# The first two weight tiles after each norm: one output group after the other, or four output groups for each part of h

## The chip, the cores and the metric

One Trainium2 chip; the program runs on one of its cores. The metric is the device time of one launch in microseconds (us), the median of several runs. TensorE (PE, its weight loads PEld) multiplies, VectorE (DVE) and ScalarE (ACT) do the rest, GpSimd (POOL) and SyncE (SP) only start transfers here.

## The reference, cut to what matters

Two transformer stacks of two layers each, on 256 tokens of width 1024, in float32. A layer of the first stack is FFN, mixer, FFN, a layer of the second mixer, FFN. Each of these ten starts with a norm, whose result h is multiplied with weights:

```
h = rms_norm(x, g) * (1 + scale) + shift             # stack 1; stack 2: rmsnorm(x, g)
ffn:    y = (silu(h @ w_gate) * (h @ w_up)) @ w_down # 1024 -> 2816 -> 1024
mixer:  proj = h @ w_in                              # queries, keys, values, gates
        three attention branches, merged by gates, then @ w_out
x = x + ...                                          # residual, then the next norm
```

So there are ten norms in all: six stand ahead of an FFN and four ahead of a mixer.

## The kernel before, in words

**Layout.** Everything is kept transposed: x, h and the results have features on the 128 partitions and the 256 tokens along the row. h has eight parts of 128 features, `h[k]`, k = 0 to 7. Weights come in tiles of 1 MB (128 x 2048 float32) in the order of use, through a ring of three slots. Each float32 number is multiplied as a high and a low part: ACT copies the tile into `whi` (L920), DVE subtracts to get `wlo` (L1346), and `blocks` (L367 to L376) does three matmuls for each 128x128 block: hhi with whi, hlo with whi, hhi with wlo. A gate, up or projection tile has 256 output features, so two output groups (chunks) of 128; each group sums over eight parts of h. That makes 8 x 3 = 24 matmuls a group, 48 a tile and 96 for two tiles. Each output group has half a PSUM bank, the first tile bank 4, the second bank 5.

**The norm.** For each part k, DVE scales x (L1410 or L1415), ACT makes the high part (L979), DVE the low part (L1419 with a shift, L1417 without) and counts `h_ready`. PE waits for `h_ready` part by part in the first output group of the first tile only (`fresh_h` in `features`, L394); the other three groups run afterwards with all of h there.

**The ring.** A slot of `whi` and `wlo` is written again when PE has counted `tile_used` for the tile in it. PE counts that at the last matmul of a tile. With tiles numbered from 0 in each stage, the split of tile 3 waits for tile 0, that of tile 4 for tile 1. Tiles 0 and 1 are split before the norm (DVE's program has both ahead of `normed`), tile 2 right after it. Each engine runs its own program in order, and the splits are written at fixed places in it (`tile_done`). In an FFN that is:

```
ACT  gate_up():  tile_done()        # split high of tile 2, then wait for tile 0
                 silu(bank 4)       # L1093
                 tile_done(False)   # split high of tile 3 (waits for tile 0)
DVE  gate_up():  tile_done(False)   # split low of tile 2
                 tile_done()        # split low of tile 3, then wait for tile 1
                 tt(a32, sil, bank 5, mult)   # L1622, counts gu_free
PE   gate_up():  wait gu_free       # from the second call on: banks 4 and 5 are read
```

PE calls `gate_up` twice at the start of an FFN, without a `down` between them, so the second call waits for the product that DVE makes of the first. In the FFN's later turns a `down` tile stands between two calls.

**The mixers.** PE does tile 0 and tile 1 by `project`, then `rotate` of the first result (L441), which needs ACT's copy out of bank 4 (L949), then tile 2, and so on. `rotate` waits for DVE's `rope` of the rotation before (L1445 to L1448); DVE's program splits the next tile ahead of each rope.

Of the kernel before, what the change touches and what calls it, by code (L numbers as in the profile page):

```python
# [29 lines left out]
P = 128  # L30
S = 256
D = 1024
KD = D // P
# [122 lines left out]
def build(nc, w, ada, xin, cin, posin, const_in, block1_in, par1_in, block2_in, norms2_in, out):  # L156
    ctx = ExitStack()
    with ctx:
        def sb(name, shape, dt=F32):
            return ctx.enter_context(nc.sbuf_tensor(name, [P] + list(shape), dt))  # L160
# [3 lines left out]
        whi = sb("whi", [RING, TW], F32R)  # L164
        wlo = sb("wlo", [RING, TW], F32R)
        x = sb("x", [KD, S])
        hhi = sb("hhi", [KD, S], F32R)
        hlo = sb("hlo", [KD, S], F32R)
# [8 lines left out]
        set_a = sb("set_a", [20, S])  # L177
# [28 lines left out]
        ps = ctx.enter_context(nc.psum_tensor("ps", [P, 8, 512], F32))  # L206
# [5 lines left out]
        def c1(name):  # L212
            a, b = BLOCK1[name]
            return blk[:, a:b]

        def c2(name):
            a, b = BLOCK2[name]
            return blk[:, a:b]
# [143 lines left out]
        def _(pe):  # L362
            T = Tally(pe, sems)
            mm = nc.tensor.matmul
            free6 = [None]
            fresh_h = [False]

            def blocks(out_ap, pairs, start=True, stop=True, skip=False):

                last = None  # L370
                for i, (sh, sl, mh, ml) in enumerate(pairs):
                    first, end = i == 0, i == len(pairs) - 1
                    mm(out_ap, sh, mh, start=start and first, stop=False, skip_group_check=skip)  # L373
                    mm(out_ap, sh, ml, start=False, stop=False, skip_group_check=skip)  # L374
                    last = mm(out_ap, sl, mh, start=False, stop=stop and end, skip_group_check=skip)  # L375
                return last  # L376

            def tile():
                slot = T.n["lo_ready"] % RING
                pe.wait_ge(*T.next("lo_ready"))  # L380
                return slot

            def wait_bank6():
                if free6[0]:
                    pe.wait_ge(*T.nth(*free6[0]))

            def open_fill():
                k = T.n["fills"]
                T.n["fills"] += 1
                if k >= 2:  # L390
                    pe.wait_ge(*T.nth("pj_out", k - 1))
                return 4 + k % 2

            def features(bank, slot, width=256, nk=KD, chunks=2):  # L394
                for i in range(chunks):
                    if fresh_h[0] and i == 0:
                        for k in range(KD):
                            pe.wait_ge(*T.next("h_ready"))
                            blocks(ps[:, bank, 0:S],
                                   [(whi[:, slot, k * width:k * width + P], wlo[:, slot, k * width:k * width + P],  # L400
                                     hhi[:, k, :], hlo[:, k, :])], start=(k == 0), stop=(k == KD - 1))
                        fresh_h[0] = False
                        continue
                    last = blocks(ps[:, bank, i * S:(i + 1) * S],
                                  [(whi[:, slot, k * width + i * P:k * width + (i + 1) * P],
                                    wlo[:, slot, k * width + i * P:k * width + (i + 1) * P],
                                    hhi[:, k, :], hlo[:, k, :]) for k in range(nk)])
                return last

            def tokens(bank, slot):  # L410
                for t in range(2):
                    last = blocks(ps[:, bank, t * S:(t + 1) * S],
                                  [(hhi[:, k, t * P:(t + 1) * P], hlo[:, k, t * P:(t + 1) * P],
                                    whi[:, slot, k * S:(k + 1) * S], wlo[:, slot, k * S:(k + 1) * S])
                                   for k in range(KD)])
                return last

            def project(kind):
                slot = tile()
                bank = open_fill()  # L420
                last = features(bank, slot) if kind == "features" else tokens(bank, slot)
                last.then_inc(*T.counts("tile_used"))
# [13 lines left out]
            def rotate(perm, src, out_ap):  # L436
                wait_bank6()
                k = T.n["rot_ready"]
                if k >= 1:
                    pe.wait_ge(*T.nth("rope_done", k))  # L440
                mm(out_ap, perm, src, start=True, stop=True).then_inc(*T.counts("rot_ready"))  # L441
                free6[0] = ("rope_done", T.n["rot_ready"])
# [139 lines left out]
                    last.then_inc(*T.counts("tile_used"))  # L582


            def gate_up():
                if T.n["g_chunks"] >= 1:
                    pe.wait_ge(*T.nth("gu_free", T.n["g_chunks"]))
                T.n["g_chunks"] += 1
                for bank in (4, 5):
                    slot = tile()  # L590
                    features(bank, slot).then_inc(*T.counts("tile_used"))
# [10 lines left out]
                last.then_inc(*T.counts("tile_used"))  # L602

            def ffn():
                gate_up()
                gate_up()
                down(0, first=True)
                with T.loop((NJ - 3) // 2, FFN_BODY):
                    for parity in (1, 0):
                        gate_up()  # L610
                        down(parity)
                gate_up()
                down(1)
                down(0, end=True)
# [3 lines left out]
            pe.wait_ge(s_blk1, 32)  # L618
            mean()
            with T.loop(DEPTH, LAYER1):  # L620
                fresh_h[0] = True
                ffn()
                mean()
                mean()
                fresh_h[0] = True

                free6[0] = None
                for i in range(4):
                    project("features")
                    if i:  # L630
                        pe.wait_ge(*T.nth("pj_out", T.n["fills"] - 1))
                        rotate(c1("perm_moba"), set_a[:, 2 * i - 2:2 * i, :], ps[:, 6, :])
                project("tokens")
                pe.wait_ge(*T.nth("pj_out", T.n["fills"] - 1))
                rotate(c1("perm_moba"), set_a[:, 6:8, :], ps[:, 6, :])
# [105 lines left out]
                free6[0] = None  # L741
                mean()
                mean()
                fresh_h[0] = True
                ffn()
                mean()
                mean()


            with T.loop(DEPTH, LAYER2) as layer:  # L750
                fresh_h[0] = True
                pe.wait_ge(s_blk2, layer * 16 + 16)
                free6[0] = None
                project("features")
                project("features")
                pe.wait_ge(*T.nth("pj_out", T.n["fills"] - 1))
                rotate(c2("perm_half"), set_a[:, 0:2, :], ps[:, 6, :])
                project("features")
# [2 lines left out]
                for i in range(2):  # L761
                    slot = tile()
# [4 lines left out]
                slot = tile()  # L767
# [11 lines left out]
                for kind in range(2):  # L779
                    pe.wait_ge(*T.next("xb_ready"))  # L780
                    bank = open_fill()
                    for i in range(2):
                        slot = tile()
                        last = blocks(ps[:, bank, 0:S],
                                      [(smallhi[:, (8 * i + k) * 30:(8 * i + k) * 30 + P],
                                        smalllo[:, (8 * i + k) * 30:(8 * i + k) * 30 + P],
                                        whi[:, slot, k * S:(k + 1) * S], wlo[:, slot, k * S:(k + 1) * S])
                                       for k in range(8)], start=(i == 0), stop=(i == 1))
# [27 lines left out]
                for h in range(HEADS):  # L816
                    a = HD * (h % 2)
                    for t in range(2):
                        col = (h - h % 2 + t) * N_CMP
                        last = mm(ps[:, 6 + h % 2, col:col + N_CMP], set_a[a:a + HD, h // 2, t * P:(t + 1) * P],  # L820
                                  kcT[a:a + HD, (h // 4) * N_CMP:(h // 4 + 1) * N_CMP], start=True, stop=True)
# [3 lines left out]
                for h in range(HEADS):  # L825
                    for t in range(2):
                        i = 2 * h + t
                        last = nc.tensor.transpose(ps[0:N_CMP, i // 4, (i % 4) * P:(i % 4 + 1) * P],
                                                   cmpl[:, i * N_CMP:(i + 1) * N_CMP], ident)
# [44 lines left out]
                for i in range(2):  # L874
# [3 lines left out]
                    for j in range(2):  # L878
                        last = mm(stat[:, j, :], c2("inv128"), sq_od[:, 2 * i + j, :], start=True, stop=True)
# [4 lines left out]
                for g in range(4):  # L884
                    for n in range(2):
                        last = mm(ps[:, g // 2, (g % 2) * S + n * P:(g % 2) * S + (n + 1) * P],
                                  vg[:, n, g * P:(g + 1) * P], c2("sgu_wT")[:, g * P:(g + 1) * P],
                                  start=True, stop=True)
# [11 lines left out]
                wait_bank6()  # L900
                free6[0] = None
                mean()
                fresh_h[0] = True
                ffn()
                mean()

# [1245 lines left out]
```

## Time and profile before

| | us |
|---|---|
| median of 3 runs | 2727.73 |
| lowest, highest | 2720.71, 2728.78 |
| span of the profiled execution | 2717.5 |
| PE busy in it | 2463.6 (91%) |
| DVE busy | 1571.8 (58%) |
| ACT busy | 1146.0 (42%) |

The span is the time from the first to the last instruction that the profiler saw, in one execution; the median is that of the launches as a whole, and is 10.2 us above the span. The profile gives no other time for its own execution. The rows that are used stand further down, in numbered groups.

### The profile page before, as it was taken

To read this page: it belongs to the slowest core of one execution; us is meant where nothing else is said; L and a number is where in the kernel's file an instruction comes from. 1 tells how busy PE (TensorE), PEld (TensorE's weight loads), DVE (VectorE), ACT (ScalarE), POOL (GpSimd) and SP (SyncE) were. 2 spreads that over 40 slices of the span, in tenths; PEclk is the share of its full clock that TensorE was granted. 3 is DMA by queue.
4 is the path that set the end of the run, shared out by engine and by line. 5 is a ranking of instruction groups with operands and counts; after the bars stand their busy time and mean duration, and the time that the engine had idled before them with its cause. 6 is when DMAs were issued, how large, how long until landed. Compare 5 with 4: busy or idle time off the path is not lost.

```text
span 2717.5 us, 47325 instructions
## 1 busy us (share of the span) xinstructions
PE 2463.6 (91%) x18492; PEld 2313.8 (85%) x18492; DVE 1571.8 (58%) x2246; ACT 1146.0 (42%) x1442; POOL 73.0 (3%) x141
## 2 busy tenths in 40 slices
PE   3998989979979989899799988989899889988998
PEld 2997978879979988778799886779899876888998
DVE  6776666555667766666554455455544555545544
ACT  3334455443334334564343344354433443454332
POOL 0100000000000000000000000000000000000000
PEclk8998989989999999999999988889999988989999
DMA  7774544435647763544345433134445331334452
GB/s 300 276 274 174 185 163 168 161 130 207 244 170 247 274 237 140 181 160 156 140 156 185 170 114 119 64 124 171 155 179 179 139 140 63 125 128 151 171 185 93
DMA packets 74149, 461.65 MB, mean 170 GB/s; under 512 B 8272, under 2 KB 8416, under 8 KB 27648
## 3 DMA queue, kind: packets, MB, share of 16 engines
q1 hardware_dynamic: 53424, 384.33, 39.5%
q0 software_dynamic: 19120, 70.43, 7.2%
q10 hardware_dynamic: 1440, 4.62, 0.4%
q8 instruction: 112, 1.84, 0.3%
q14 instruction: 53, 0.43, 0.0%
HBM read 458.30 MB, written 1.05 MB: 169 GB/s over the span
## 4 chain that ended last, share of the span: by engine, by line
PE 85%; DVE 6%; ACT 4%; issue 3%; DMA 1%; DVEq 1%; ACTq 0%; SPq 0%
PE ps L373 25%; PE ps L374 24%; PE ps L375 24%; PE ps L430 2%; PE ps L490 1%; PE ps L441 1%; PE ps L457 1%; DMA set_a<-in_ada 1%; ACT whi L920 1%; PE ps L470 1%; DVE wlo L1346 1%; PE ps L456 1%; DVE x L1431 1%; PE ps L491 1%; PE ps L849 0%
## 5 line engine op out<-in xcount | busy, mean ns | idle before, releaser
L373 PE MATMUL ps<-hhi,whi 128*128 128x256 f32 x3792 | 1113.7, 294 | 65.5 <-DVE hlo L1419 32.2
L1346 DVE TENSOR_TENSOR wlo<-raw,whi 128x2048 fp32r<-128x2048 f32 x360 | 824.3, 2291 | 551.8 <-ACT whi L920 544.8
L374 PE MATMUL ps<-hlo,whi 128*128 128x256 f32 x3792 | 1088.9, 287 | 0.0
L375 PE MATMUL ps<-hhi,wlo 128*128 128x256 f32 x3792 | 1087.7, 287 | 0.0
L920 ACT ACTIVATE whi<-raw 128x2048 fp32r<-128x2048 f32 x360 | 687.8, 1910 | 529.6 <-PE ps L375 526.4
L373 PEld LDWEIGHTS ps<-hhi,whi 128*128 128x128 f32 x3792 | 741.8, 196 | 94.7 <-DVE hlo L1419 38.2
L374 PEld LDWEIGHTS ps<-hlo,whi 128*128 128x128 f32 x3792 | 744.5, 196 | 4.6 <-issue 4.4
L375 PEld LDWEIGHTS ps<-hhi,wlo 128*128 128x128 f32 x3792 | 743.2, 196 | 0.0
L373 PE MATMUL ps<-yhi,whi 128*128 128x256 f32 x1440 | 409.0, 284 | 0.0
L374 PE MATMUL ps<-ylo,whi 128*128 128x256 f32 x1440 | 407.8, 283 | 0.0
L375 PE MATMUL ps<-yhi,wlo 128*128 128x256 f32 x1440 | 407.8, 283 | 0.0
L373 PEld LDWEIGHTS ps<-yhi,whi 128*128 128x128 f32 x1440 | 276.6, 192 | 1.6 <-issue 1.3
L374 PEld LDWEIGHTS ps<-ylo,whi 128*128 128x128 f32 x1440 | 276.7, 192 | 0.0
L375 PEld LDWEIGHTS ps<-yhi,wlo 128*128 128x128 f32 x1440 | 276.6, 192 | 0.0
L1371 DVE CUSTOM_DVE_ANT_0 adat<-adat,cact 128x1024 f32<-128x1024 f32 x128 | 155.5, 1220 | 6.0 <-issue 4.5
L1093 ACT ACTIVATE ff<-ps 128x512 f32<-128x512 f32 x66 | 39.4, 597 | 247.3 <-PE ps L375 247.3
L430 PE MATMUL ps<-set_a,const 128*128 128x256 f32 x136 | 48.1, 514 | 97.3 <-DVE set_a L1399 97.3
L430 PEld LDWEIGHTS ps<-set_a,const 128*128 128x128 f32 x136 | 32.5, 254 | 108.6 <-DVE set_a L1399 70.1
L993 ACT ACTIVATE bufB<-bufA,nmax 128x128 f32<-128x128 f32 (+1 forms) x160 | 71.1, 447 | 85.6 <-DVE nmax L1462 52.5
L1054 ACT ACTIVATE ff<-ps,gate_b 128x256 f32<-128x256 f32 x96 | 40.2, 470 | 153.6 <-PE ps L375 153.6
L1945 POOL DMA_DIRECT2D adat<-in_ada x126 | 66.5, 528 | 1160.5 <-DVE adac L1371 590.6
L373 PE MATMUL ps<-whi,hhi 128*128 128x256 f32 x320 | 94.6, 296 | 0.0
(237 smaller groups left out, 2153.0 us busy)
## 6 DMA issues: line engine op xcount, KB each, us to landing
raw<-in_w SPq DMA_DIRECT2D x360, 1024.0 KB, 4.8
adat<-in_ada POOLq DMA_DIRECT2D x128, 512.0 KB, 4.8
raw<-in_ada SPq DMA_DIRECT2D x4, 512.0 KB, 11.4
blk<-in_block POOLq DMA_DIRECT2D x2, 990.5 KB, 5.0
set_a<-in_ada SPq DMA_DIRECT2D x3, 512.0 KB, 25.1
raw<-in_ada ACTq DMA_DIRECT2D x2, 512.0 KB, 11.9
set_b<-in_ada ACTq DMA_DIRECT2D x2, 512.0 KB, 17.6
x<-in_x SPq DMA_DIRECT2D x1, 1024.0 KB, 18.7
```

What stands on the lines that cost most here:

```text
L373: mm(out_ap, sh, mh, start=start and first, stop=False, skip_group_check=skip)
L374: mm(out_ap, sh, ml, start=False, stop=False, skip_group_check=skip)
L375: last = mm(out_ap, sl, mh, start=False, stop=stop and end, skip_group_check=skip)
L430: last = mm(stat[:, 0, :], c("inv1024"), sq[:, i // 2 * 4 + i % 2, :], start=(i == 0), stop=(i == 3))
L441: mm(out_ap, perm, src, start=True, stop=True).then_inc(*T.counts("rot_ready"))
L920: A(whi[:, slot, :], raw[:, slot, :], ACT.Copy).then_inc(*T.counts("hi_ready"))
L993: last = A(bufB[:, u % 2, a:b], bufA[:, u % 2, a:b], ACT.Exp, bias=nmax[:, u % 2, i:i + 1], scale=-1.0, accum_out=esum[:, u % 2, i:i + 1])
L1054: last = A(gs[:, 2 * i + j, :], bank[:, j * S:(j + 1) * S], ACT.Identity if later else ACT.Tanh, scale=0.5, bias=columns[:, j:j + 1])
L1093: A(sil, ps[:, 4, :].rearrange("p (c s) -> p c s", c=2), ACT.Silu)\
L1346: tt(wlo[:, slot, :], raw[:, slot, :], whi[:, slot, :].bitcast(F32), ALU.subtract)\
L1371: nc.vector.tensor_tensor_reduce(adat[:, slot, :], adat[:, slot, :], cact[:, :], 1.0, 0.0, ALU.mult, ALU.add, out_ap).then_inc(*T.counts(" ...
L1945: g.dma_start(adat[:, i, :], ada[bass.ds(turn * 2 + (18 + i), 1), :, :] .rearrange("a p n -> p (a n)")).then_inc(sems[f"ada_full{i}"], 16)
```

## The change

`features` loses its special case. A new `features_abreast` does the first two tiles after a norm together: for each part k of h, as it arrives, it does the two output groups of the first tile and the two of the second (12 matmuls), and then goes to the next part. PSUM is used as before (banks 4 and 5). The first tile's `tile_used` is counted at part 7, six matmuls before the end of the pair. It is called in the first `gate_up` of each FFN and for the first two projections of each mixer, so after all ten norms. The programs of ACT, DVE, POOL and SP are the same as before.

```
+            def features_abreast():
+                slots = [tile()]
+                for k in range(KD):
+                    pe.wait_ge(*T.next("h_ready"))
+                    for j in range(2):
+                        if k == 0 and j == 1:
+                            slots.append(tile())
+                        for i in range(2):
+                            col = k * 256 + i * P
+                            last = blocks(ps[:, 4 + j, i * S:(i + 1) * S],
+                                          [(whi[:, slots[j], col:col + P], wlo[:, slots[j], col:col + P],
+                                            hhi[:, k, :], hlo[:, k, :])],
+                                          start=(k == i == 0), stop=(k == KD - 1), skip=True)
+                        if k == KD - 1:
+                            last.then_inc(*T.counts("tile_used"))
...
             def features(bank, slot, width=256, nk=KD, chunks=2):
                 for i in range(chunks):
-                    if fresh_h[0] and i == 0:
-                        for k in range(KD):
-                            pe.wait_ge(*T.next("h_ready"))
-                            blocks(ps[:, bank, 0:S],
...
-            def gate_up():
+            def gate_up(fresh=False):
                 if T.n["g_chunks"] >= 1:
                     pe.wait_ge(*T.nth("gu_free", T.n["g_chunks"]))
                 T.n["g_chunks"] += 1
+                if fresh:
+                    features_abreast()
+                    return
...
             def ffn():
-                gate_up()
+                gate_up(fresh=True)
                 gate_up()
                 down(0, first=True)
...
-                for i in range(4):
-                    project("features")
-                    if i:
-                        pe.wait_ge(*T.nth("pj_out", T.n["fills"] - 1))
-                        rotate(c1("perm_moba"), set_a[:, 2 * i - 2:2 * i, :], ps[:, 6, :])
+                T.n["fills"] += 2
+                features_abreast()
+                for i in range(1, 4):
+                    if i >= 2:
+                        project("features")
+                    pe.wait_ge(*T.nth("pj_out", T.n["fills"] - 1))
+                    rotate(c1("perm_moba"), set_a[:, 2 * i - 2:2 * i, :], ps[:, 6, :])
```

The order on PE at the start of the first FFN, before: three matmuls of the first output group for a part of h, then the wait for the next part.

```order
L398 ISA [waits lo_ready]
L373 MATMUL ps<-hhi,whi 128x256 [waits h_ready]
L374 MATMUL ps<-hlo,whi 128x256
L375 MATMUL ps<-hhi,wlo 128x256
L398 REGISTER_ALU
L373 MATMUL ps<-hhi,whi 128x256 [waits h_ready]
```

The same place in the changed kernel (lines moved by one), from the end of the first tile's six matmuls for part 0 to the wait for part 1.

```order
L379 REGISTER_ALU
L372 MATMUL ps<-hhi,whi 128x256 [waits lo_ready]
L373 MATMUL ps<-hlo,whi 128x256
L374 MATMUL ps<-hhi,wlo 128x256
L372 MATMUL ps<-hhi,whi 128x256
L373 MATMUL ps<-hlo,whi 128x256
L374 MATMUL ps<-hhi,wlo 128x256
L398 REGISTER_ALU
L372 MATMUL ps<-hhi,whi 128x256 [waits h_ready]
```

The second tile's six matmuls for part 0, and its wait for its split, have moved ahead of the wait for part 1 of h.

The order on DVE in the same FFN, before, from the last low part of h to the product that frees banks 4 and 5 (`ff<-ff,ps`); `adat` is a side computation that this FFN has beside it.

```order
L1419 SCALAR_TENSOR_TENSOR hlo<-set_a,modf,hhi 128x256 [waits hh_ready]
L1345 ISA
L1346 TENSOR_TENSOR wlo<-raw,whi 128x2048 [waits hi_ready]
L1370 ISA
L1371 ISA adat,adac<-adat,cact 128x1024 [waits ada_full0]
L1371 ISA adac 128x1
L1345 REGISTER_ALU
L1346 TENSOR_TENSOR wlo<-raw,whi 128x2048 [waits hi_ready]
L1353 REGISTER_ALU
L1621 ISA [waits tile_used]
L1622 TENSOR_TENSOR ff<-ff,ps 128x512 [waits sil_ready]
```

And in the changed kernel:

```order
L1428 SCALAR_TENSOR_TENSOR hlo<-set_a,modf,hhi 128x256 [waits hh_ready]
L1354 ISA
L1355 TENSOR_TENSOR wlo<-raw,whi 128x2048 [waits hi_ready]
L1379 ISA
L1380 ISA adat,adac<-adat,cact 128x1024 [waits ada_full0]
L1380 ISA adac 128x1
L1354 REGISTER_ALU
L1355 TENSOR_TENSOR wlo<-raw,whi 128x2048 [waits hi_ready]
L1362 REGISTER_ALU
L1630 ISA [waits tile_used]
L1631 TENSOR_TENSOR ff<-ff,ps 128x512 [waits sil_ready]
```

Nothing moved on DVE but the line numbers: the low split of tile 3 (the second `wlo`) stands ahead of the product in both.

## Rows read from the trace of the kernel before

**Rows 1.** The page: the span, and the chain that ended last by engine.

```profile
span 2717.5 us, 47325 instructions
...
PE 85%; DVE 6%; ACT 4%; issue 3%; DMA 1%; DVEq 1%; ACTq 0%; SPq 0%
```

**Rows 2.** The waits of PE: line, releaser, total us, times, longest us.

```profile
PE ps L373 <- DVE hlo L1419: 32.2, 9, 16.7
PE ps L373 <- DVE hlo L1563: 14.5, 4, 3.6
...
PE ps L373 <- DVE ff L1622: 6.3, 6, 1.1
```

**Rows 3.** Timeline of PE, first norm: start, length, work, [idle before, releaser].

```profile
49.22 0.58 PE L373 MATMUL ps<-hhi,whi 128*128 128x256 f32 x1 [16.74 <-DVE hlo L1419]
...
55.09 0.28 PE L373 MATMUL ps<-hhi,whi 128*128 128x256 f32 x1
...
63.60 0.28 PE L375 MATMUL ps<-hhi,wlo 128*128 128x256 f32 x1
64.83 0.38 PE L373 MATMUL ps<-hhi,whi 128*128 128x256 f32 x1 [0.95 <-DVE ff L1622]
```

**Rows 4.** Timeline of PE, the tenth norm: first and last matmul of the pair.

```profile
2509.65 0.38 PE L373 MATMUL ps<-hhi,whi 128*128 128x256 f32 x1 [2.48 <-DVE hlo L1417]
...
2523.59 0.28 PE L375 MATMUL ps<-hhi,wlo 128*128 128x256 f32 x1
```

**Rows 5.** Windows, first norm's pair: busy by engine, PEclk, DMA share, GB/s.

```profile
49.20:52.80 3.60, 3.58 (x14) 3.28 (x15) 3.60 (x10) 2.08 (x5) 0.00 (x0) 0.50 0.93 339
```

**Rows 6.** Timeline of ACT, first FFN, behind the norm.

```profile
58.16 0.60 ACT L1093 ACTIVATE ff<-ps 128x512 f32<-128x512 f32 x1 [0.99 <-PE ps L375]
58.65 1.90 ACT L920 ACTIVATE whi<-raw 128x2048 fp32r<-128x2048 f32 x1
```

**Rows 7.** Timeline of DVE, first FFN, from the split of tile 3.

```profile
60.59 2.29 DVE L1346 TENSOR_TENSOR wlo<-raw,whi 128x2048 fp32r<-128x2048 f32 x1 [1.25 <-ACT whi L920]
64.01 0.69 DVE L1622 TENSOR_TENSOR ff<-ff,ps 128x512 f32<-128x512 f32 x1 [1.13 <-PE ps L375]
```

**Rows 8.** Timeline of ACT, second FFN (third norm).

```profile
607.35 1.28 ACT L1093 ACT_TABLE_LOAD   x1 [2.37 <-PE ps L375]
608.64 0.60 ACT L1093 ACTIVATE ff<-ps 128x512 f32<-128x512 f32 x1
609.14 1.91 ACT L920 ACTIVATE whi<-raw 128x2048 fp32r<-128x2048 f32 x1
```

**Rows 9.** Timeline of DVE, second FFN.

```profile
611.08 2.29 DVE L1346 TENSOR_TENSOR wlo<-raw,whi 128x2048 fp32r<-128x2048 f32 x1 [3.76 <-ACT whi L920]
613.29 0.68 DVE L1622 TENSOR_TENSOR ff<-ff,ps 128x512 f32<-128x512 f32 x1
```

**Rows 10.** Timeline of PE, second FFN: the restart behind the pair.

```profile
614.10 0.38 PE L373 MATMUL ps<-hhi,whi 128*128 128x256 f32 x1 [1.09 <-DVE ff L1622]
```

**Rows 11.** Windows behind PE's waits of 3.6 us at 553, 1315 and 1904.

```profile
558.20:561.20 3.00, 3.00 (x16) 3.00 (x16) 2.14 (x3) 0.93 (x1) 0.53 (x1) 0.50 0.34 94
...
1319.10:1322.20 3.10, 3.05 (x14) 3.05 (x15) 2.25 (x3) 1.95 (x2) 0.00 (x0) 0.52 0.00 0
...
1907.80:1912.90 5.10, 5.02 (x23) 5.03 (x24) 2.31 (x2) 1.98 (x2) 0.64 (x1) 0.50 0.55 202
```

**Rows 12.** Windows: the loop of the first FFN behind its start.

```profile
76.00:240.00 164.00, 164.00 (x1369) 164.00 (x1369) 116.10 (x130) 61.17 (x39) 14.78 (x28) 1.00 0.77 275
```

**Rows 13.** Timeline of DVE, first mixer: the first rope.

```profile
277.47 0.69 DVE L1445 TENSOR_TENSOR set_a<-set_a,tables 128x512 f32<-128x512 f32 x1 [1.90 <-PE ps L441]
...
278.84 0.69 DVE L1448 TENSOR_TENSOR set_a<-set_a,rstd 128x512 f32<-128x512 f32 x1
```

**Rows 14.** Timeline of PE, first mixer: the pair's last matmul, the second rotation.

```profile
276.30 0.28 PE L375 MATMUL ps<-hhi,wlo 128*128 128x256 f32 x1
...
283.02 1.02 PE L441 MATMUL ps<-set_a,blk 128*128 128x512 f32 x2
```

More of the change, by code:

```diff
@@ L365, in _ @@
             free6 = [None]
-            fresh_h = [False]
             def blocks(out_ap, pairs, start=True, stop=True, skip=False):
@@ L392, in open_fill @@
                 return 4 + k % 2
+            def features_abreast():
[13 more added lines that the diff above has]
+                            last.then_inc(*T.counts("tile_used"))
             def features(bank, slot, width=256, nk=KD, chunks=2):
                 for i in range(chunks):
-                    if fresh_h[0] and i == 0:
-                        for k in range(KD):
-                            pe.wait_ge(*T.next("h_ready"))
-                            blocks(ps[:, bank, 0:S],
[L400 to L403, printed above, removed]
                     last = blocks(ps[:, bank, i * S:(i + 1) * S],
@@ L620, in _ @@
             with T.loop(DEPTH, LAYER1):
-                fresh_h[0] = True
                 ffn()
@@ L624, in _ @@
                 mean()
-                fresh_h[0] = True
                 free6[0] = None
-                for i in range(4):
-                    project("features")
-                    if i:
-                        pe.wait_ge(*T.nth("pj_out", T.n["fills"] - 1))
-                        rotate(c1("perm_moba"), set_a[:, 2 * i - 2:2 * i, :], ps[:, 6, :])
+                T.n["fills"] += 2
[5 more added lines that the diff above has]
+                    rotate(c1("perm_moba"), set_a[:, 2 * i - 2:2 * i, :], ps[:, 6, :])
                 project("tokens")
@@ L743, in _ @@
                 mean()
-                fresh_h[0] = True
                 ffn()
@@ L750, in _ @@
             with T.loop(DEPTH, LAYER2) as layer:
-                fresh_h[0] = True
                 pe.wait_ge(s_blk2, layer * 16 + 16)
                 free6[0] = None
-                project("features")
-                project("features")
+                T.n["fills"] += 2
+                features_abreast()
                 pe.wait_ge(*T.nth("pj_out", T.n["fills"] - 1))
@@ L902, in _ @@
                 mean()
-                fresh_h[0] = True
                 ffn()
```

## The prediction

> **What bounds the kernel now.** I read the page first, then PE's waits, then the stretch behind a norm engine by engine. The chain that ended last lies on PE for 85% of the span [rows 1]: PE's own time and its waits are what the end depends on. Of the waits, two concern this change [rows 2]. PE waits for the low part of h in the six norms of the first stack (32.2 us, of which 16.7 stand at the program's start ahead of any h). It waits six times, once an FFN, for DVE's product that frees banks 4 and 5: 6.3 us, so about 1 us each. The four waits for L1563, 3.6 us each, stand in the output projections; I use them only for what PE does after a wait of that length. Inside an FFN, once it has started, PE has no gap: 164.00 us busy of 164 [rows 12]. So nothing there takes up a delay of the FFN's start, and every microsecond PE gains or loses at the start of a stage moves the end.
>
> **The pair of tiles before.** In the first norm PE starts at 49.22, the second output group starts at 55.09 and the last of the 96 matmuls at 63.60 [rows 3]. From 55.09 on there are 71 steps in 8.51 us, 0.12 us each. At that pace the first 24 matmuls would take 2.9 us; they take 5.87. So 3 us is the most the change can win there. Two things share these 3 us: h comes slower than PE works, and PE runs at a granted clock of 0.50 (1.2 GHz) for 3.6 us after its start [rows 5]. The pair takes 14.38 us from first to last start in the first norm and 13.94 in the tenth [rows 3, 4]; the mean of the ten is 14.40.
>
> **What the change removes.** A part of h now has 12 matmuls behind it, 1.44 us at full clock and twice that at half clock, while h comes about every 0.73 us (5.87 us for eight parts [rows 3]). So PE waits for the first part only, as before, and the other waits go. The half clock stays, for PE starts after the same pause. Behind three of the 3.6 us waits, dense matmuls at half clock are to be seen: 16 in 3.0 us, 14 in 3.1 and 23 in 5.1 (the fourth wait as the third) [rows 11]. Against 0.12 us a matmul that costs 3.0 - 1.9 = 1.1, 1.4, 2.3 and 2.3 us, 1.8 on average. I take 2.0 for the start of a pair, as PE has been without dense work for longer there. The pair then takes 95 x 0.12 + 2.0 = 13.4 us, 1.0 less than now. Ten norms: -10 us. The ends: if the half clock costs nearly the whole 3 us, little is won (0.3 a norm, -3); if PE is granted the full clock at once, the pair takes 11.4 (3.0 a norm, -30).
>
> **What the change moves: the release of the first tile.** This is the cost, in the six FFNs. Before, tile 0 is released halfway, 48 matmuls (5.8 us) ahead of the pair's end. Now it is released six matmuls ahead: 0.72 us. On that release hang, in the programs' order, silu on ACT, then the high split of tile 3 on ACT, then the low split of tile 3 on DVE, and only behind it in DVE's queue the product that frees the banks, for which PE's second `gate_up` waits. None of these needs to come in this order for the data's sake (the product doesn't need tile 3), but the queues hold them so, and the change leaves them so.
>
> The chain from rows: in the first FFN silu starts at 58.16, the high split at 58.65 (0.49) [rows 6], the low split at 60.59 (1.94) [rows 7]; where the product follows the low split without a gap, it comes 613.29 - 611.08 = 2.21 later [rows 9]; PE starts 64.83 - 64.01 = 0.82 after the product's start [rows 3, 7]. Sum 5.46, plus 0.03 from a matmul's end to ACT's start (55.09 + 23 x 0.12 + 0.28 = 58.13 against 58.16 [rows 3, 6]). With E the end of the pair's last matmul, PE goes on at E - 0.72 + 0.03 + 5.46 = E + 4.77. Now it goes on at E + 0.95 [rows 3]. Loss 3.82 us. That holds for the two FFNs of this form, the first of each layer of the first stack.
>
> In the other four, ACT loads silu's table behind the wait for tile 0: load at 607.35, silu at 608.64, high split at 609.14 [rows 8], low split 611.08 and product 613.29 [rows 9], PE at 614.10 [rows 10]. That is 6.75 us from load to PE, so PE goes on at E - 0.72 + 0.03 + 6.75 = E + 6.06, against E + 1.09 [rows 10]. Loss 4.97 us. In all: 2 x 3.82 + 4 x 4.97 = 27.5 us. What covered the chain before was PE's own work on the second tile, 5.8 us; with the pair abreast this cover is down to 0.72.
>
> **The clock behind the new wait.** The six new waits last 4.8 to 6.1 us, longer than the 3.6 us behind which rows 11 show a granted clock of 0.50 and 0.52. So the first part of tile 2 runs at half clock, which no FFN has there now. At 1.8 us each: 10.8 us. The ends are 0 and 6 x 2.3 = 14.
>
> The Trainium skill, in "TensorE: Matmul & The Clock Gate", section "HAM oscillation — how this bites in real kernels", speaks against the change in two ways. A PE that waits between bursts pays the warm-up again after each wait; by this the six waits cost as above, and without it the sum would be 17.5 instead of 28.3. And it advises running all of K for one output before waiting, so that PE stays warm, which the change gives up; by that advice the pair would gain nothing and the sum would be 38.3. The trace bears out the first (rows 11) and not the second: before the change PE does run all of K for one output, and is at 0.50 all the same [rows 5].
>
> **The mixers.** Here the same chain delays DVE's rope, not PE at once. The low split of tile 3 ends 3.95 us after E (the sum above up to the product), the rope takes 2.06 us (277.47 to 278.84 + 0.69 [rows 13]), so it is done at E + 6.0. PE asks for it at the second rotation, which started 283.02 - 276.58 = 6.44 us after E [rows 14]. Slack 0.4 us: no wait, cost 0, at most some 0.5 us in each of four if the chain is a little longer. The next rope comes about a microsecond later than now, a full tile (5.8 us) ahead of the rotation that needs it.
>
> **What else moves.** The number of matmuls and weight loads is the same. The second tile is needed at the pair's start instead of 8.6 us later; both its splits stand ahead of the norm in ACT's and DVE's programs, cost 0. Transfers: the load into tile 3's slot of `raw` starts about as much later as PE does, and the tile it brings is needed four tiles later, cost 0.
>
> **Sum.** -10 + 27.5 + 10.8 = +28.3 us. Against the profiled execution: 2717.5 [rows 1] + 28.3 = 2745.8 us of span. The median of the runs stands 10.2 us above that span; I carry this difference along: 2727.7 + 28.3 = **2756 us**, 1.0% slower.
>
> **Rivals.**
> 1. *The clock holds at the new waits.* PE goes on at 2.4 GHz behind them: -10 + 27.5 = +17.5, 2745 us. For it: the change makes PE denser just ahead of the wait. Against it: PE is dense ahead of the waits of rows 11 too, and they are shorter.
> 2. *The pair gains nothing.* Half clock lasts so long in the dense pair that it eats the waits won, or the four mixers begin to wait for their ropes: 27.5 + 10.8, less 0 to 3, plus up to 2: +38, 2766 us. For it: the slack of 0.4 us. Against it: rows 11 have half clock for 3 to 5 us, not 7.
> 3. *The clock is full everywhere.* Ten pairs at 11.4 us win 30, and the six waits cost only their 27.5: -2.5, no change. Against it: rows 5 and 11.
> 4. *Faster: the chain stays covered.* The gain of the pairs stands alone, -10 us, 2718 us. Its place is DVE's queue in the six FFNs; it decides in favour if release to PE's restart takes less than 0.72 + 0.95 = 1.7 us, or if the product comes ahead of tile 3's split. For it: the data don't ask for this order. Against it: the programs do, and the chain measures 5.5 and 6.75 us.
>
> **How the numbers follow.** Forecast 70%, rival 1 12%, rival 2 10%, rivals 3 and 4 4% each. Within 0.3% (8.2 us), about the least a measurement of this kernel tells from no change, lies rival 3; faster rival 4; slower the rest, 92%. For the range I take the forecast with its unknown costs (gain 3 to 20 us of the pairs, 7 to 14 us for the clock), reaching to rivals 1 and 2, and some us for the spread of the runs before (2720.7 to 2728.8): 2740 to 2768. Rivals 3 and 4 and the tails are left out.
>
> **What would show it.** PE's wait for L1622's product (L1631 now): six waits of 4.7 and 6.0 us, some 33 us in total instead of 6.3, with DVE's low split of tile 3 right ahead of the product. Granted clock 0.50 for 3 to 5 us behind each. One wait for h a norm, the pair 13.4 us. No new wait of the rotations (L441). The prediction is wrong if the waits for the product stay near 1 us, or if PE's first tile behind them runs at full clock.

## The result, and the profile after

The changed kernel takes 2759.7 us (median of 4 runs, 2755.7 to 2764.7), the kernel before beside it 2728.3 us (2720.7 to 2730.7). The ratio is 1.0123, with a 95% interval of 1.0104 to 1.0142: slower, by 28 to 39 us. Forecast were 2756 us and +28.3.

The page of the changed kernel, and its waits of PE (line, releaser, total, times, longest); they answer to [rows 1] and [rows 2]:

```profile
span 2763.0 us, 47321 instructions
...
PE 85%; DVE 5%; ACT 4%; issue 3%; DVEq 1%; DMA 1%; ACTq 0%; SPq 0%
```

```profile
PE ps L372 <- DVE ff L1631: 34.0, 6, 6.1
PE ps L372 <- DVE hlo L1428: 31.7, 6, 16.6
PE ps L372 <- DVE hlo L1572: 14.5, 4, 3.6
PE ps L372 <- DVE hlo L1426: 12.6, 4, 5.2
...
PE ps L450 <- DVE set_a L1457: 0.8, 2, 0.4
```

The wait for the product (L1631, L1622 before) has risen from 6.3 to 34.0 us in the same six places. For h (L1428, L1426) PE now waits ten times, once a norm. The rotations (L450) wait no longer for DVE's rope than before (0.8 us, twice).

PE in the first FFN, where [rows 3] stood: first and last matmul of the pair, then the restart.

```profile
49.23 0.58 PE L372 MATMUL ps<-hhi,whi 128*128 128x256 f32 x1 [16.62 <-DVE hlo L1428]
...
62.36 0.28 PE L374 MATMUL ps<-hhi,wlo 128*128 128x256 f32 x1
67.41 0.58 PE L372 MATMUL ps<-hhi,whi 128*128 128x256 f32 x1 [4.77 <-DVE ff L1631]
```

The pair is 1.25 us shorter (13.13 instead of 14.38 from first to last start), and PE stands for 4.77 us behind it. What it waits for, on ACT and on DVE ([rows 6, 7] before):

```profile
61.96 0.60 ACT L1102 ACTIVATE ff<-ps 128x512 f32<-128x512 f32 x1 [4.78 <-PE ps L374]
62.46 3.70 ACT L929 ACTIVATE whi<-raw 128x2048 fp32r<-128x2048 f32 x2
```

```profile
64.39 2.29 DVE L1355 TENSOR_TENSOR wlo<-raw,whi 128x2048 fp32r<-128x2048 f32 x1 [5.04 <-ACT whi L929]
66.60 0.68 DVE L1631 TENSOR_TENSOR ff<-ff,ps 128x512 f32<-128x512 f32 x1
```

Silu starts 0.68 us ahead of the pair's end (62.64), and the high split, the low split and the product follow without a gap, with DVE idle for 5 us ahead of its part. In the second FFN the table load heads the chain (before: [rows 8 to 10]):

```profile
617.74 1.28 ACT L1102 ACT_TABLE_LOAD   x1 [5.98 <-PE ps L374]
619.04 0.60 ACT L1102 ACTIVATE ff<-ps 128x512 f32<-128x512 f32 x1
```

```profile
624.48 0.58 PE L372 MATMUL ps<-hhi,whi 128*128 128x256 f32 x1 [6.12 <-DVE ff L1631]
```

Behind the wait the granted clock is low. The windows are the pair's start and rest, the wait, and what follows (busy by engine, PEclk, DMA share, GB/s); the first answers to [rows 5]:

```profile
49.20:53.00 3.80, 3.77 (x17) 3.77 (x18) 3.80 (x10) 2.26 (x5) 0.00 (x0) 0.50 0.87 328
53.00:62.70 9.70, 9.64 (x81) 9.44 (x79) 4.85 (x7) 4.62 (x6) 0.53 (x1) 1.00 0.33 119
62.70:67.40 4.70, 0.00 (x0) 0.00 (x0) 2.92 (x3) 3.46 (x2) 0.00 (x0) 0.92 0.24 94
67.40:70.40 3.00, 2.99 (x14) 3.00 (x15) 2.93 (x5) 0.00 (x0) 0.04 (x1) 0.50 0.78 273
```

PE leaves the pair at full clock and starts tile 2 at half. Both profiles hold 18492 matmuls, outside the pairs in the same order, so the start of each can be set against the start of the one in its place before. In this way PE in the first FFN is 1.25 us ahead at the pair's end, 2.57 behind at the restart, 5.20 behind 48 matmuls later, and 5.20 behind at its last. So the losses are at two places, and nothing in the rest of the FFN gives any back.

All ten stages in this way: pairs -11.1 us, waits of the six FFNs +27.7, half clock behind these waits +13.4 (2.6, 2.4, 1.5, 1.9, 2.4, 2.6), sum +30.0. The two profiled executions lie further apart, 2763.0 - 2717.5 = 45.5 us. Most of the other 15.5 us is in the middle of the mixers, where the instructions are the same (more below). Part of it is the choice of executions: every run on record took 1.6 to 2.0 us more than its span, so the profile before is, by this estimate, of an execution of about 2719 us, well under the median of 2728, while that of the changed kernel took 2764.7, the longest of its four. The 10.2 us between median and span that the text ahead carries along are mostly this, and no fixed cost of a launch.

### The profile page after: what moved, and what is told of

The parts are those of the page before. It is cut to its first block, busy times and chain, and to the rows that moved or that the text cites. A ratio compares the mean times of both kernels' runs of the same rounds, so it can differ in the third digit from the quotient of the medians.

```text
span 2763.0 us, 47321 instructions
## 1 busy us (share of the span) xinstructions
PE 2482.1 (90%) x18492; PEld 2334.2 (84%) x18492; DVE 1570.9 (57%) x2246; ACT 1145.3 (41%) x1442; POOL 73.3 (3%) x141
## 4 chain that ended last, share of the span: by engine, by line
PE 85%; DVE 5%; ACT 4%; issue 3%; DVEq 1%; DMA 1%; ACTq 0%; SPq 0%
PE ps L372 25%; PE ps L373 25%; PE ps L374 25%; PE ps L439 2%; PE ps L499 1%; PE ps L450 1%; ACT whi L929 1%; PE ps L466 1%; DMA set_a<-in_ada 1%; PE ps L479 1%; PE ps L465 1%; DVE x L1440 1%; DVE wlo L1355 1%; DVEq L1633 1%; PE ps L500 1%
## 5 line engine op out<-in xcount | busy, mean ns | idle before, releaser
L372 PEld LDWEIGHTS ps<-hhi,whi 128*128 128x128 f32 x3792 | 751.1, 198 | 116.4 <-DVE wlo L1355 36.2
```

## The experiments

Eight kernels, each in five rounds beside runs of the kernel before on the same chip; that took 2724.0 us in the first four (25 runs) and 2722.0 in the last four (11 runs). Times are medians. Differences to the changed kernel are taken between the two ratios to before, in parts of 2724 us.

| kernel | us | ratio to before, 95% |
|---|---|---|
| the changed kernel | 2759.7 | 1.0123 (1.0104 to 1.0142) |
| e8: before, only the release late | 2762.7 | 1.0142 (1.0122 to 1.0162) |
| e6: changed, table load early | 2742.8 | 1.0069 (1.0053 to 1.0084) |
| e4: changed, PE kept busy in the waits | 2738.6 | 1.0054 (1.0038 to 1.0070) |
| e3: abreast in the mixers only | 2721.9 | 0.9995 (0.9983 to 1.0008) |
| e2: two groups abreast | 2720.8 | 0.9979 (0.9967 to 0.9991) |
| e1: changed, product first | 2715.4 | 0.9969 (0.9957 to 0.9982) |
| e7: e2, norms kept busy, table early | 2701.7 | 0.9917 (0.9900 to 0.9933) |
| e5: e2, norms kept busy | 2698.1 | 0.9910 (0.9892 to 0.9927) |

**e8, the late release alone.** The kernel before; in the first `gate_up` of an FFN the two tiles are issued thus:

```
+ features(4, tile())                      # no release here
+ slot = tile()
+ features(5, slot, chunks=1)
+ for ks in (range(0, 6), range(6, KD)):   # release of tile 0, then of tile 1
+     blocks(..., [... for k in ks], ...).then_inc(*T.counts("tile_used"))
```

> The kernel before, its output groups one after the other, with one edit: in the first gate_up of each FFN the first tile's release is counted six matmuls ahead of the pair's end instead of at its own last matmul. Theory (the late release is the cost, not the order of the output groups): the pair lasts 14.4 us as before, the six waits for the product rise from 6.3 to 34 us, with half clock behind them; +27.7 and about +13: 40 us more than before, 2764 us by a before of 2724, so slower than the changed kernel, which has the pair's gain beside it. Rival (the order of the groups is the cost): no change, 2724 us.

Measured 1.0142, 38.7 us over before. The waits of PE for the product, in its profile:

```profile
PE ps L373 <- DVE ff L1632: 34.0, 6, 6.1
```

The same 34.0 us as in the changed kernel, with the output groups one after the other. Matched by matmul, the half clock behind these waits costs 13.1 us here. The late release makes the loss, whatever the order of the groups.

**e1, the product ahead of the split.** The changed kernel; on DVE, in the first `gate_up`:

```
- tile_done()                              # low split of tile 3, wait for tile 1
+ v.wait_ge(*T.next("tile_used"))
  ... tt(a32, sil, bank 5, mult).then_inc(gu_free)
+ split_low()
```

> The changed kernel with one edit on DVE: in the first gate_up of an FFN the product that frees banks 4 and 5 stands ahead of the low split of tile 3 instead of behind it; PE's order stays four output groups abreast. Theory (queue order): the 34 us of waits are the chain silu, high split, low split ahead of the product. Without the splits in it PE goes on about 1.0 us behind the pair in two FFNs and about 2.0 us in the four that load silu's table behind the release, 10 us of waits in all instead of 34, and no half clock behind them: 24 + 13 = 37 us less than the changed kernel, so about 2722 us, 6 us under the kernel before. Rival (the order of the output groups costs by itself, through PSUM banks in turn or late results): the time stays near 2750 us and the wait for the product stays at several us.

Measured 0.9969: 42 us less than the changed kernel (37 expected), and faster than before. PE's waits for the product, and its restart in the second FFN:

```profile
PE ps L372 <- DVE ff L1634: 10.4, 6, 2.1
```

```profile
612.49 0.38 PE L372 MATMUL ps<-hhi,whi 128*128 128x256 f32 x1 [2.13 <-DVE ff L1634]
```

10.4 us instead of 34.0, with PE's order untouched. The chain stood in DVE's queue and not in the data. Matched by matmul, no FFN loses anything behind the restart, and in the window behind it the granted clock is 1.00: these waits of 1 to 2 us left the clock up.

```profile
612.40:615.40 3.00, 2.91 (x24) 2.92 (x25) 1.93 (x1) 2.84 (x2) 0.00 (x0) 1.00 0.00 0
```

**e6, the table load early.** The changed kernel; ACT's wait for `gu_free` comes ahead of its wait for the tile, so that the load falls between them:

```
+ split_ahead()                            # the high split that tile_done made
+ act.wait_ge(*T.nth("gu_free", T.n["sil_ready"]))
+ act.wait_ge(*T.next("tile_used"))
- tile_done()                              # high split, then wait for tile 0
- act.wait_ge(*T.nth("gu_free", T.n["sil_ready"]))
```

> The changed kernel with ACT's two waits ahead of the first silu of an FFN in the other order, so that silu's table is loaded ahead of the wait for the first tile in all six FFNs. Theory: the four waits of 6.1 us become 4.8 us, 5.2 us less in all, and nothing else changes: 2752 us by a changed kernel of 2757. Rival (the table load is hidden by something else on the way): 2757 us.

Measured 1.0069, 14.7 us less than the changed kernel, three times what was expected. The wait did as foretold:

```profile
PE ps L372 <- DVE ff L1637: 28.6, 6, 4.8
```

5.4 us less. Besides, the half clock behind the waits cost 1.4 us in each of the six FFNs here, 8.4 in all instead of 13.4. The shorter waits alone can't be the reason: in the first and the fourth norm's FFN the wait is the changed kernel's (4.77 us in the first), and there too it cost 1.4 us instead of 2.6 and 1.5. In the first FFN the half clock lasted some 3 us behind the restart here and 6 in the changed kernel. Two windows of e6, then the changed kernel's second (its first, 67.40:70.40, stands above):

```profile
67.80:70.80 3.00, 2.94 (x14) 2.95 (x15) 2.91 (x5) 0.00 (x0) 0.00 (x0) 0.50 0.76 265
71.10:74.10 3.00, 3.00 (x27) 3.00 (x27) 2.67 (x4) 0.00 (x0) 0.76 (x2) 1.00 0.79 240
```

```profile
70.40:73.40 3.00, 3.00 (x16) 3.00 (x16) 2.71 (x4) 0.00 (x0) 1.02 (x2) 0.50 0.68 244
```

Whether the edit or the execution made it shorter isn't shown. Waits and clock make 10.4 of the 14.7, the pairs (13.07 us in the mean instead of 13.28) another 2.1 in these two profiles; the rest is not accounted for.

**e4, PE kept busy in the wait.** The changed kernel, and behind each FFN's pair:

```
+ for i in range(36):
+     mm(ps[:, 7, 0:S], hhi[:, 0, 0:P], hhi[:, 0, :], start=True, stop=True)
```

> The changed kernel, with 36 matmuls that belong to nothing (hhi with hhi into the unused bank 7) behind each FFN's pair, 4.3 us of PE work inside the waits of 4.8 and 6.1 us. Theory (the clock behind the wait costs 2.2 us an FFN): PE goes on at the same moment but at the full clock, 13 us less than the changed kernel, about 2747 us. Rival (the half clock behind the wait doesn't matter, since other engines set the pace there): 2760 us as the changed kernel.

Measured 1.0054, 18.8 us less than the changed kernel (13 expected). PE in the first FFN, the 36 matmuls and the restart; then the window behind it:

```profile
63.02 4.48 PE L601 MATMUL ps<-hhi 128*128 128x256 f32 x36
67.95 0.38 PE L372 MATMUL ps<-hhi,whi 128*128 128x256 f32 x1 [0.45 <-DVE ff L1633]
```

```profile
67.90:70.90 3.00, 2.95 (x24) 2.96 (x25) 2.92 (x5) 0.00 (x0) 0.01 (x1) 1.00 0.77 273
```

PE goes on 4.77 us behind the pair, as in the changed kernel, but 24 matmuls fit into 3.0 us instead of 14. Matched by matmul, none of the six FFNs loses anything in the 48 matmuls behind the restart. So the 13.4 us there are the clock's.

**e2, two groups abreast.** In `features_abreast` the loops over tiles and parts change places:

```
+ for j in range(2):
+     slot = tile()
+     for k in range(KD):
+         if j == 0: pe.wait_ge(*T.next("h_ready"))
+         for i in range(2): last = blocks(...)
+     last.then_inc(*T.counts("tile_used"))
```

> Only the two output groups of the first tile are done abreast for each part of h, six matmuls a part; the second tile follows whole, so the first tile is released 48 matmuls ahead of the pair's end as in the kernel before. ACT and DVE as they are. Theory (late release): no new wait for the product (about 1 us each, 6 in all), the pair 13.3 to 13.5 us instead of 14.4, so some 10 us less than before, 2718 us. Rival (the gain is given back later in the mixers, some 2 us in each): about 2724 to 2727 us. Rival (the gain needs four groups, since six matmuls a part don't cover the 0.73 us between parts at full clock): pair 14 us and no change that can be told, 2726 us.

Measured 0.9979, 5.7 us under before (2.5 to 9.0): less than the 10 of the first theory. The pairs did as foretold (13.4 us in the mean of ten), and so did the restart behind them:

```profile
611.78 0.38 PE L372 MATMUL ps<-hhi,whi 128*128 128x256 f32 x1 [1.09 <-DVE ff L1629]
```

The waits for the product are back at 6.3 us in all. Two groups abreast already give nearly the whole gain of the pair, 9.8 us in ten. Why only some 6 us are left isn't shown: in its profile the mixers, each with the norm behind it, take 2.8 us longer in all than before, though their pairs are 0.0 to 1.9 us shorter, and the norms behind the FFNs 3.3 us longer.

**e3, abreast in the mixers only.** `gate_up` keeps the old order (`fresh_h` as before); the mixers call `features_abreast`.

> Four groups abreast in the four mixers only; the six FFNs as in the kernel before. Theory: the mixers gain 1.7 us each at their start with no new wait, 7 us in all, about 2721 us. Rival: their attention gives it back, as in the profile of the changed kernel (its mixers end 0.5, 1.2, 0.9 and 5.3 us longer than before): 2728 to 2735 us. In either case the six waits for the product are back at 1 us each, and the difference to the changed kernel, 31 to 38 us, is what the FFNs lose.

Measured 0.9995: no difference that can be told from none, and clearly not the whole 7 us. The FFNs' part of the loss is confirmed (34.9 us between this and the changed kernel; the waits for the product are back at 6.3 us). Between its two theories for the mixers it doesn't decide. Their pairs do gain 1.9 us in three of four, 0.4 in the fourth, of which the first rotation and the matmuls behind it give back 0.2 to 0.3 each. Later parts give back more, or not: with the norm behind each, the four mixers sum to +7.8, -0.2, +4.5, -4.8 and -1.3 us against before in the profiles of the changed kernel, e1, e3, e4 and e6, whose instructions in the mixers are the same. The attention part of the second stack's second mixer, before, changed and e4, 98 us each:

```profile
2222.00:2320.00 98.00, 91.09 (x482) 64.38 (x482) 49.62 (x177) 39.49 (x101) 0.00 (x0) 0.83 0.16 55
```

```profile
2252.50:2350.50 98.00, 92.17 (x456) 64.52 (x454) 47.20 (x174) 38.89 (x97) 0.00 (x0) 0.78 0.15 55
```

```profile
2237.00:2335.00 98.00, 91.36 (x483) 64.59 (x483) 49.65 (x178) 39.76 (x101) 0.00 (x0) 0.83 0.15 55
```

The granted clock goes back and forth between its two levels there. Its mean over the part differs (0.78 against 0.83), and fewer matmuls fall into the changed kernel's window (456 against 482 and 483). A stretch at full clock before, and the one at half clock behind it, which lasts 20.3 us before and 23.6 in the changed kernel:

```profile
2244.30:2291.90 47.60, 45.02 (x290) 34.65 (x288) 28.48 (x88) 19.66 (x48) 0.00 (x0) 1.00 0.26 89
2292.10:2312.40 20.30, 20.30 (x58) 10.84 (x58) 7.43 (x42) 6.98 (x25) 0.00 (x0) 0.50 0.00 0
```

```profile
2326.40:2350.00 23.60, 23.59 (x66) 12.02 (x64) 7.27 (x41) 7.01 (x24) 0.00 (x0) 0.50 0.00 0
```

The kernel before varies in the same way by itself: of its 25 runs the ten shortest (up to 2721.8 us) have a mean granted clock of 0.944 to 0.948, the four longest (from 2729.4 us) 0.938 to 0.941. What moves it from one execution to the next I have not settled.

**e5 and e7, the norms kept busy.** e2 with `filler(n)`, n matmuls of yhi with yhi into bank 7: 12 ahead of the first mean, 34 between two means, 12 behind the last; e7 has e6's edit too.

> The kernel with two output groups abreast (e2), with matmuls that belong to nothing in PE's pauses of the norms (12 ahead of the first mean, 34 between two means, 12 ahead of h; yhi with yhi into bank 7; none at the program's start). Theory (the half clock is what is left of the pair's cost): the pair takes 11.5 to 12 us instead of 13.4 in nine norms, 15 us less, and the means, eight passes of 3.0 to 3.8 us at half clock, get up to 1.5 us shorter each, 17 of them: e2 less 15 to 40 us, 2680 to 2705 us. Rival (the pauses stay long enough for the clock to fall, or the fillers delay the means): 2720 us or more.

> The kernel with two groups abreast, the fillers in the norms, and silu's table loaded ahead of the release (e6's edit). Theory: as e5_warm_norm, the table load costs nothing there since the chain is covered by the second tile: 0 to 0.6 us less than e5. Rival: at full clock the second tile covers less and the table load shows, 4 x 1.3 us less than e5.

Measured 0.9910 and 0.9917, the fastest of all; between the two no difference can be told, so the 5 us of e7's rival don't show. The norm ahead of the first mixer in e5:

```profile
244.31 2.11 PE L437 MATMUL ps<-set_a,const 128*128 128x256 f32 x8 [0.47 <-DVE set_a L1423]
246.07 4.42 PE L442 MATMUL ps<-yhi 128*128 128x256 f32 x34
253.80 3.26 PE L437 MATMUL ps<-set_a,const 128*128 128x256 f32 x8 [3.31 <-DVE set_a L1423]
256.50 2.36 PE L442 MATMUL ps<-yhi 128*128 128x256 f32 x12
259.69 0.39 PE L372 MATMUL ps<-hhi,whi 128*128 128x256 f32 x1 [0.83 <-DVE hlo L1443]
```

The pair behind it takes 11.93 us, and 12.2 in the mean of ten instead of e2's 13.4. Of the 19 us against e2, 12 are the pairs. What lies between a stage's last matmul and the next pair, the means with the rest of the norm, is 8.3 us shorter in all in e5's profile than in e2's (nine norms); how much of that is chance isn't shown. 2698 us is inside what was expected (2680 to 2705), in its upper half: 34 fillers leave 3.3 us of pause ahead of the second mean, and in two of the norms that have fillers the pair still takes 13.0 us.

## Why the prediction was right

**The late release.** Forecast: PE goes on 4.77 us behind the pair's end E in two FFNs and 6.06 us in four. Measured: 4.77 and 6.12, and 34.0 us of waits for 2 x 4.77 + 4 x 6.06 = 33.8. This step carried the sum, and e8 and e1 show it from both sides: late release alone brings the whole wait, the product ahead of the split takes it away.

**The pair.** Forecast 13.4 us, measured 13.28 (12.90 to 14.16); -11.1 us for -10. The rival that gives the pair no gain is out.

**The clock behind the wait.** Forecast 10.8 us from other waits of 3.6 us [rows 11], measured 13.4. Too small by a fifth, of the right kind: e4 takes all of it away with the wait left in place. The size isn't fixed by the wait: it was 13.1 us in e8's profile and 8.4 in e6's, where two of the six waits are the same and cost less all the same, so that 10.8 came this near is in part luck. The rival that the clock holds is out.

**The mixers.** No new wait for DVE's rope came up, as reckoned. The first rotation, which the working leaves out, starts a little later behind the pair, 0.2 to 0.3 us a mixer with the matmuls behind it. And the gain was taken to stay: of the 7 us that e3 was to win, about 1.4 show (between -5 and +2 us against before). This step was too simple: between a mixer's start and its end lies attention work whose time varies by more than the gain.

**The sum.** +28.3 forecast, +30.0 by the three terms as measured, +33.5 by the ratio. The 3 to 4 us left are within the ratio's interval; e1, e4 and e6 each lie about 5 us lower against the changed kernel than waits and clock give, so some of it may be real. The pairs of the changed kernel's profile are 0.6 to 2.1 us longer in all than theirs. And of its pairs' gain 5.9 us lie in the mixers; if only e3's 1.4 of that stay, the terms make 34.5. Where the rest lies stays open.

The Trainium skill's advice to run all of K for one output before waiting ("TensorE: Matmul & The Clock Gate", section "HAM oscillation — how this bites in real kernels") would, put to this case, have taken the pair's gain away; e1 and e2 measure a gain with it broken. That is no test of the advice as it stands there: the page gives it for thin M and waits on DMA, and PE here waited for h, which DVE makes, inside the run over K. The section's other statement, that a PE that waits between bursts starts the next one cold, here at half clock, agrees with the 13.4 us that e4 takes away at waits of 4.8 to 6.1 us; e1's waits of 1 to 2 us cost nothing.

## What to carry to other kernels

When work is reordered so that it fills a wait, look at what its end releases: a buffer freed later moves everything that hangs on it, and queues that run in order put things into that chain which the data don't ask for. Here a smaller step (two groups abreast) or one line moved on another engine (product ahead of split) turns +1.2% into -0.2 and -0.3%. Count the clock as part of a wait's price: behind the pauses of 4.8 to 6.1 us here PE lost another 1.4 to 2.6 us.

## What was not expected of the hardware

Matmuls that belong to nothing, in pauses PE has anyway, pay: 36 in each of six waits took 18.8 us off the changed kernel (13.4 of them shown to be the clock behind the waits), and up to 58 a norm took 19 us off e2. The spread between executions of one program is large next to such effects (2719.5 to 2732.1 us for the kernel before), and two single profiles, 45.5 us apart here, overstate a change that the timed runs put at 33.5 us.
